# State update in four row groups and mixing units ahead of the scan, in a two-layer hybrid decoder step

## The diff under test

Sample rows of x are written twice, so that a fourth transpose gives a tile with the 64 sample tokens in rows 0 to 63 and again in rows 64 to 127. Group B's own rows are laid out in four groups of 32, and the eight state-update products go to four row groups with a bank each (two of them the banks of the log decays), with a wait for the next step's masked products ahead of them; VectorE adds four blocks of 256 columns in place of two of 512. The sums of the decays of the eight sequences become one product of 256 columns, prepared by one VectorE multiplication. The u and gate units of mixing tiles 2 and 5 are computed between the B and C tiles, the fourth of them in place of 22 of the 26 filling products, and are kept in SBUF by ScalarE until the mixing stage. The u unit of mixing tile 0 stands in the last scan step behind the state read, and its gate unit behind that step. The mixing stage is written out instead of a loop. The diff, cut:

```diff
+N_EARLY = 2 * len(EARLY)
+N_G = 2 * (2 * KF + KD) + 1 + 2 * N_GROUPS + 2 * KI + 3 * KD - N_EARLY + KD + 2 * KD + KD
...
+def early_at(i):
+
+    return U0["bc"] + (4, 6, 8, 12)[i]
+
+
+EARLY_AFTER, EARLY_BANK = (2, 3, 5), (2, 3, 1)
+
+
+def bc_at(c):
+
+    return U0["bc"] + c + min(max(c - N_GROUPS + 1, 0), N_EARLY - 1)
+
...
+def mix_at(k):
+
+    return U0["mix"] + N_EARLY + 4 * k - 2 * sum(e < k for e in EARLY)
...
+        twice = sb("twice", [P, 2, SAMPLE + T])
+        early_row = sb("early_row", [P, T])
...
-        bm = c.take(SEQS, P, rows=SAMPLE)
+        bm = c.take(2, P)
+        xdec = c.take(4, P)
+        dtd = c.take(4, N_HEADS)
+        own_half = c.take(SEQS // 2, rows=SAMPLE)
...
+        own_a = c.take(SEQS, N_HEADS, rows=SAMPLE)
...
+        early = [t_b[:, 2, :], t_b[:, 3, :], c.take(T), early_row[:, :]]
...
+        def update_bank(r, left):
+
+            if r < 2:
+                return kb[2 + r]
+            if left == 0:
+                return (kb[0], gb[Z_BANK])[r - 2]
+            return gb[XS_BANK] if left == 1 and r == 3 else gb[r]
...
+            def evict_early(L, i, bank):
+
+                act.wait_ge(e_full, L * N_EARLY + i + 1)
+                act.activation(early[i], bank[:, 0:T], ACT.Copy).then_inc(e_done, 1)
...
-                for b in range(2):
-                    cols = slice(b * 4 * P, (b + 1) * 4 * P)
-                    ins = dve.tensor_tensor(so[:, cols], so[:, cols], kb[2 + b][:, :], ALU.add)
+                for r in range(4):
+                    b0 = r % 2 * SEQS // 2 + r // 2 * 2
+                    cols = slice(b0 * P, (b0 + 2) * P)
+                    ins = dve.tensor_tensor(so[:, cols], so[:, cols], update_bank(r, left)[:, 0:2 * P], ALU.add)
...
-                        ins = dve.scalar_tensor_tensor(a4[:, c, :, :], rep(dt[:, c, :], 2, 1), -1.0, rep(ea[:, :], 2, 1), ALU.mult, ALU.mult)
-                    ins.then_inc(a4_done, 1)
+                        dve.scalar_tensor_tensor(a4[:, c, :, :], rep(dt[:, c, :], 2, 1), -1.0, rep(ea[:, :], 2, 1), ALU.mult, ALU.mult)
+                    dve.drain()
+                    dve.tensor_tensor(own_a[:, :, :], rep(a4[0:SAMPLE, 0, 0, :], SEQS, 1), rep(con[0:SAMPLE, C_BLK:C_BLK + SEQS], N_HEADS, 2),
+                                      ALU.mult).then_inc(a4_done, 1)
...
+                    if k in EARLY:
+                        i = EARLY.index(k)
+                        dve.wait_ge(e_done, L * N_EARLY + 2 * i + 2)
+                        u_in, gate_in, s_full = early[2 * i], early[2 * i + 1], m + 1
+                    else:
+                        dve.wait_ge(g_full, L * N_G + m + 1)
+                        u_in, gate_in, s_full = gb[U_BANK][:, 0:T], gb[GATE_BANK][:, 0:T], m + 3
...
             def x_token_major(L, t, q):
                 pe.wait_ge(xbc_done, L * NXBC + 2 * N_GROUPS + t + 2)
                 for c, (c0, n) in enumerate(CHUNKS):
-                    ins = pe.transpose(kb[0][:, c * P:(c + 1) * P], xs[:, q, c0:c0 + P], cc(C_ID))
-                ins.then_inc(xt_full, 1)
-
-            def ssd_step(L, t, q, g, first, last):
+                    pe.transpose(kb[0][:, c * P:(c + 1) * P], xs[:, q, SAMPLE + c0:SAMPLE + c0 + P], cc(C_ID))
+                pe.transpose(kb[0][:, 3 * P:4 * P], xs[:, q, 0:P], cc(C_ID)).then_inc(xt_full, 1)
+
+            def mix_unit(L, k, n):
+
+                evicted(L, M0["mix"] + n - 3 if k == 0 else mix_bank_at(max(e for e in range(k) if e not in EARLY)) + n)
+                unit(L, mix_at(k) + n, (mix_at(k) + n) % RING, (U_BANK, GATE_BANK)[n], ahi, alo, 0, True, True)
+
+            def early_unit(L, i, bank):
+
+                u = early_at(i)
+                pe.wait_ge(w_lo, L * UNITS + u + 1)
+                for j in range(UT):
+                    w = slice(j * P, (j + 1) * P)
+                    ins = pe.matmul(bank[:, 0:T], whi[:, u % RING, w], ahi[:, j, :], start=j == 0, stop=False)
+                    if j == 0:
+                        ins.then_inc(w_free, 1)
+                    pe.matmul(bank[:, 0:T], whi[:, u % RING, w], alo[:, j, :], start=False, stop=False)
+                    ins = pe.matmul(bank[:, 0:T], wlo[:, u % RING, w], ahi[:, j, :], start=False, stop=j == UT - 1)
+                ins.then_inc(e_full, 1)
+
+            def ssd_step(L, t, q, g, first, last, left=None):
...
+                if last:
+                    mix_unit(L, 0, 0)
...
+                if last:
+                    pe.wait_ge(y_read, kt + 1)
+                else:
+                    pe.wait_ge(m_done, kt + 2)
+                if left == 1:
+                    pe.wait_ge(xbc_done, L * NXBC + 2 * N_GROUPS + t + 3)
                 half = SAMPLE // 2
-                for b in range(SEQS // 2):
-                    for r in range(2):
+                for b in range(2):
+                    for r in range(4):
                         rows = slice(r * half, (r + 1) * half)
-                        ins = pe.matmul(kb[2 + r][:, b * P:(b + 1) * P], bm[rows, r * SEQS // 2 + b, :], xdec[rows, 0, :], start=True, stop=True)
+                        ins = pe.matmul(update_bank(r, left)[:, b * P:(b + 1) * P], bm[rows, b, :], xdec[rows, 3, :], start=True, stop=True)
...
+                        early_unit(L, 0, kb[EARLY_BANK[0]])
+                    elif c == N_GROUPS:
+                        early_unit(L, 1, kb[EARLY_BANK[1]])
...
+                pe.wait_ge(e_done, L * N_EARLY + 1)
+                early_unit(L, 2, kb[EARLY_BANK[2]])
                 from_bc(N_GROUPS + 2)
+                pe.wait_ge(e_done, L * N_EARLY + 2)
...
-                for b in range(SEQS):
-                    ins = pe.matmul(kb[3][:, 2 * DK + b * N_HEADS:2 * DK + (b + 1) * N_HEADS], con[0:SAMPLE, C_BLK + b:C_BLK + b + 1].broadcast_to([SAMPLE, P]),
-                                    a4[0:SAMPLE, 0, 0, :], start=True, stop=True)
-                ins.then_inc(cum_full, 1)
+                pe.matmul(kb[3][:, 2 * DK:2 * DK + SEQS * N_HEADS], cc(C_ONE, P, SAMPLE), own_a[:, :, :].rearrange("p b h -> p (b h)"),
+                          start=True, stop=True).then_inc(cum_full, 1)
+                pe.wait_ge(e_done, L * N_EARLY + 3)
...
-                fill(10)
+                pe.wait_ge(xbc_done, L * NXBC + 2 * N_GROUPS + 1)
+                early_unit(L, 3, gb[Z_BANK])
                 b_times_c(3)
-                fill(16)
+                fill(4)
...
-                def mix(k, first):
-                    for n, bank in ((0, U_BANK), (1, GATE_BANK)):
-                        room(L, M0["mix"] + 3 * k + n, 3)
-                        unit(L, U0["mix"] + 4 * k + n, slot_of("mix", n), bank, ahi, alo, 0, True, True)
-                    if first:
+                    ssd_step(L, KI - per + j, j % 2, N_GROUPS - 1, j == 0, j == per - 1, per - 1 - j)
+
+
+                for k in range(KD):
+                    at, m = mix_at(k), mix_bank_at(k)
+                    if k not in EARLY:
+                        for n in range(2):
+                            if k + n:
+                                mix_unit(L, k, n)
+                        at, m = at + 2, m + 2
+                    if k == 0:
                         pe.wait_ge(b_done, L * N_B + KF + KI)
                         mean(L, ST_Y)
-                    room(L, M0["mix"] + 3 * k + 2, 3)
+                    evicted(L, M0["mix"] - 1 if k == 0 else mix_bank_at(k) - 1)
                     for n in range(2):
-                        unit(L, U0["mix"] + 4 * k + 2 + n, slot_of("mix", 2 + n), SB_BANK, bhi, blo, UT * n, n == 0, n == 1)
-                        if first and n == 0:
+                        unit(L, at + n, (at + n) % RING, SB_BANK, bhi, blo, UT * n, n == 0, n == 1)
+                        if k == n == 0:
                             spread(L, ST_Y)
-
-                mix(0, True)
-                with pe.Fori(1, KD) as k:
-                    mix(k, False)
```

More of the change, by code:

```diff
@@ L132, in slot_of, with mix_bank_at, stored_at @@
     return (U0[phase] + n) % RING
+def early_at(i):
[5 more added lines that the diff above has]
+    return U0["mix"] + N_EARLY + 4 * k - 2 * sum(e < k for e in EARLY)
+def mix_bank_at(k):
+    return M0["mix"] + 3 * k - 2 * sum(e < k for e in EARLY)
+def stored_at(u):
+    for i in range(N_EARLY):
+        if u == early_at(i):
+            return U0["mix"] + 4 * EARLY[i // 2] + i % 2
+    for c in range(2 * N_GROUPS):
+        if u == bc_at(c):
+            return U0["bc"] + c
+    if u == U0["ssd"] + N_EARLY - 1:
+        return U0["ssd"]
+    if U0["ssd"] + N_EARLY < u < U0["mix"] + N_EARLY:
+        return u - N_EARLY
+    for k in range(KD):
+        if mix_at(k) <= u < mix_at(k + 1):
+            return U0["mix"] + 4 * k + u - mix_at(k) + (2 if k in EARLY else 0)
+    return u
 def z_bank(last):
@@ L355, in build @@
         s_out = sem("y_stored")
+        e_full = sem("early_unit_full")
+        e_done = sem("early_unit_evicted")
+        e_gate = sem("early_gate_scaled")
         def cc(c, n=P, rows=P):
```

(86 more changed lines are left out.)

71 lines of the change are left out of this document (45 added, 26 removed).

## The program it belongs to

```python
proj = h @ prm['w_in'][l]
z, xbc, dt_raw = ...; u, g_ssd, g_pool = ...
xbc = silu(depthwise_causal_conv(full, conv_w, conv_b))
dt = softplus(dt_raw + dt_bias); a_neg = -exp(a_log)
# ssd_scan, by chunks
acum = cumsum(dtc * a_neg)
y_intra = einsum('bcijgr,bcjgrp->bcigrp', cb[..., None] * lmat, xdt)
cs = einsum('bcjgn,bcjgrp->bcgrpn', bc, xdt * decay_end[..., None])
s_next = s * exp(acum[:, :, -1])[..., None, None] + cs        # the state update
y = y_intra + einsum('bcign,bcgrpn->bcigrp', cc, prev) * exp(acum)[..., None]
y = rmsnorm((y + d_skip * xs) * silu(z)); ssd_out = y @ w_ssd_branch
pooled = trailing_means(u) - u; pool_out = (pooled @ w_grp * scale) @ w_pool_branch
merged = sigmoid(g_ssd) * ssd_out + sigmoid(g_pool) * pool_out
out = merged @ w_out
```

## Baseline

| what | value |
| --- | --- |
| median of the runs | 1997.44 us |
| the profiled execution, its own time | 1998.15 us |
| its span | 1996.4 us |
| TensorE busy | 1960.8 us (98%) |
| VectorE, ScalarE, GpSimd busy | 46%, 48%, 62% |
| TensorE's share of the chain that ended last | 87% |
| mean granted clock of the span | 0.99 |
| 288 to 334 us (B and C tiles, decay sums, layer 0): TensorE busy, clock | 44.12 of 46 us, 0.93 |
| 1277 to 1326 us (the same, layer 1) | 46.81 of 49 us, 0.93 |
| 334 to 512 us (the scan, layer 0) | 177.40 of 178 us, 1.00 |
| TensorE's waits for chained states (the product of line 1412), in all | 2.7 us |
| 512 to 550 us (last scan step, first mixing tile, layer 0) | 35.71 of 38 us, 0.91 |

### One profiled run, no edit

One profiled execution on the slowest core, in us unless ns is written; L12 is line 12 of the kernel. 1 busy time (PEld: TensorE's weight loads), 2 busy tenths in 40 slices (PEclk: granted clock), 3 DMA queues, 4 the chain that ended last, 5 costly groups with the idle time before them and its releaser, 6 DMA issues.

```text
span 1996.4 us, 39920 instructions
## 1 busy us (share of the span) xinstructions
PE 1960.8 (98%) x13684; PEld 1911.9 (96%) x13684; DVE 928.1 (46%) x1840; ACT 965.4 (48%) x1714; POOL 1244.4 (62%) x564
## 2 busy tenths in 40 slices
PE   8999999999999999999999999999999999999998
PEld 8999999999899999999999999899999999999997
DVE  4222047888646426221052210678885462364422
ACT  4334357777533444343354333677774334444432
POOL 5666764555566666667766677545555666666675
PEclk9999999999999999999999999999999999999999
DMA  4444433555544443444434444335555444434453
GB/s 172 147 137 153 158 117 110 175 168 173 163 153 148 140 147 111 142 137 157 154 113 144 147 154 158 103 113 175 173 176 164 142 142 147 154 110 147 147 166 113
DMA packets 87707, 292.08 MB, mean 146 GB/s; under 512 B 16336, under 2 KB 17488, under 8 KB 87632
## 3 DMA queue, kind: packets, MB, share of 16 engines
q1 hardware_dynamic: 68544, 249.13, 37.4%
q10 hardware_dynamic: 19088, 41.97, 6.0%
HBM read 269.11 MB, written 21.95 MB: 146 GB/s over the span
## 4 chain that ended last, share of the span: by engine, by line
PE 87%; DVE 5%; ACT 3%; issue 1%; DVEq 1%; DMA 1%; POOL 1%; ACTq 0%; SPq 0%; POOLq 0%
PE gb L1198 23%; PE gb L1202 23%; PE gb L1201 23%; PE gb L1214 2%; PE gb L1217 2%; PE gb L1221 2%; PE kb L1423 2%; DVE alo L833 2%; ACT ahi L516 1%; PE kb L1387 1%; PE kb L1380 1%; DVE x L855 1%; PE kb L1412 1%; POOL wlo L397 1%; PE kb L1405 1%
## 5 line engine op out<-in xcount | busy, mean ns | idle before, releaser
L397 POOL TENSOR_TENSOR wlo<-wraw,whi 128x1024 fp32r<-128x1024 f32 x474 | 1140.5, 2406 | 662.3 <-ACT whi L483 626.2
L1198 PE MATMUL gb<-ahi,whi 128*128 128x336 f32 (+1 forms) x1920 | 615.1, 320 | 5.1 <-ACT bc L583 3.7
L1202 PE MATMUL gb<-ahi,wlo 128*128 128x336 f32 (+1 forms) x1920 | 609.2, 317 | 0.0
L1201 PE MATMUL gb<-alo,whi 128*128 128x336 f32 (+1 forms) x1920 | 608.6, 317 | 0.0
L483 ACT ACTIVATE whi<-wraw 128x1024 fp32r<-128x1024 f32 x469 | 490.0, 1053 | 203.9 <-PE gb L1198 146.2
L1198 PE MATMUL gb<-bhi,whi 128*128 128x336 f32 (+1 forms) x1240 | 391.1, 315 | 1.1 <-DVE blo L1149 0.7
L1201 PE MATMUL gb<-blo,whi 128*128 128x336 f32 (+1 forms) x1240 | 388.9, 314 | 0.0
L1202 PE MATMUL gb<-bhi,wlo 128*128 128x336 f32 (+1 forms) x1240 | 388.9, 314 | 0.0
L1198 PEld LDWEIGHTS gb<-ahi,whi 128*128 128x128 f32 x1920 | 364.3, 190 | 9.3 <-ACT bc L583 5.3
L1201 PEld LDWEIGHTS gb<-alo,whi 128*128 128x128 f32 x1920 | 364.6, 190 | 0.0
L1202 PEld LDWEIGHTS gb<-ahi,wlo 128*128 128x128 f32 x1920 | 363.1, 189 | 0.0
(11 more groups left out here) (210 smaller groups left out, 2358.2 us busy)
## 6 DMA issues: line engine op xcount, KB each, us to landing
wraw<-wts SPq DMA_DIRECT2D x474, 512.0 KB, 3.2
ssm_o<-tail ACTq DMA_DIRECT2D x32, 576.0 KB, 4.1
st<-ssm_in ACTq DMA_DIRECT2D x32, 512.0 KB, 3.3
x<-x_in ACTq DMA_DIRECT2D x2, 672.0 KB, 5.2
pool_o<-tail ACTq DMA_DIRECT2D x2, 540.0 KB, 4.6
y<-fo ACTq DMA_DIRECT2D x4, 256.0 KB, 2.2
tail<-pst_in ACTq DMA_DIRECT2D x2, 480.0 KB, 6.2
cst<-cst_in SPq DMA_DIRECT2D x2, 288.0 KB, 3.7
```

The costliest lines, as they stand in the source:

```text
L397: pool.tensor_tensor(wlo[:, s, :], wraw[:, s, :], whi[:, s, :].bitcast(F32), ALU.subtract).then_inc(w_lo, 1)
L1198: ins = pe.matmul(gb[bank][:, 0:n], whi[:, slot, w], xh, start=first and j == 0, stop=False)
L1201: pe.matmul(gb[bank][:, 0:n], whi[:, slot, w], xl, start=False, stop=False)
L1202: ins = pe.matmul(gb[bank][:, 0:n], wlo[:, slot, w], xh, start=False, stop=last and j == tiles - 1)
```

## A guess before measuring

The prediction took TensorE, busy 98% of the span, to bound the kernel. Its terms, 10.5 + 5.6 + 6 + 3 + 5 + 6 - 9 = 27 us saved, gave 1970 us, with a range of 1956 to 1986 us.

## Measured

Change in run time: +0.85%.

The kernel after the change took 2014.57 us (median of 4 runs, 2010.76 to 2015.52); the kernel before, run beside it, 1997.49 us. The ratio is 1.0085 (95% interval 1.0073 to 1.0097): the change costs 17 us. The profiled execution took 2014.63 us, with a span of 2012.8 us.

A forecast was written before the change was run, and what follows sets the result against it.

The forecast's parts named there:

- 4 us for new waits: Allowance against the gain, for all new waits the changed order would bring: 4 us.
- Four row groups, 0.33 us in each of 32 steps: Scan steps: state update falls from 1.16 to about 0.6 us, less a fourth transpose; 0.33 us counted a step, 10.5 in all.
- VectorE's 0.42 us wait for the x product: Scan steps: VectorE waited about 0.42 us in each, against some 0.25 us more work it would get.
- decay sums 5.6: Ahead of the scan: decay sums fall from 6.6 us in both layers to about 1, saving 5.6 us.
- fills 6: Ahead of the scan: 44 of 52 filling products, worth 6 us, give way to a unit needed anyway.
- idle 3 us: Ahead of the scan: the other early units fill TensorE's idle time, gaining 3 us over both layers.
- At the scan's end, 5 us: Scan's end: the u unit fills TensorE's waits of 3.4 us for state products and 2.7 for chained states; 5 us counted.
- 2 us for a tail covered by less work: Scan's end, a cost: the last step's tail is covered by one unit less, 2 us.
- 3.2 us for banks to be emptied: A cost: where a mixing tile has no units of its own, one bank must be emptied first, 0.8 us four times.
- Clock, 6 us: Ahead of the scan and at its end: clock of 0.93 and 0.91 lost some 3 us each per layer; denser work returns 6 us.
- The named way to be slower: Weights for four row groups go in one by one, 0.13 us a record, giving 2013 us; chance of slower 0.04.

## Afterwards

### Why the prediction was wrong

I forecast 1970 us, 27 us faster; it was 2014.57 us, 17 us slower. The main cause: with four weight units moved ahead of the scan, ScalarE came to make the high part of the first step's z unit only behind the emptying of the last of them. GpSimd works in order and needs that high part for a remainder that stands ahead of the causal maskings of C·B, which the scan's first step needs. GpSimd idled 19.26 us, TensorE waited 3.99 us in each layer and then ran for a while at the lower clock, which made the start of the scan 13.7 us longer over both layers. With nothing altered but GpSimd's order (maskings ahead of that remainder) the kernel took 1998.27 us, 16.3 us less.

**The failed step.** In the prediction's sum, all that the new order could cost elsewhere stood as "4 us for new waits". I had read what TensorE would issue and save, and not what each instruction of ScalarE and GpSimd would then wait for. The start of the scan alone took 13.7 us. A second collision took 9.5 us: at the last change of group one of the three short VectorE writes of B's rows ran behind a GpSimd product and took 2.60 us instead of 0.42. With these writes moved ahead of that product, the kernel took 2006.44 us, 8.1 us less. With both edits it took 1997.19 us, the time before; so the two together are worth the whole loss, though not as a plain sum, and of the 27 us forecast nothing was left: 4.7 us gained around the scan went into a scan that was 5.9 us longer.

**Four row groups, 0.33 us in each of 32 steps.** The mechanism held: the update fell from 1.09 to 0.66 us, and with 0.11 us for the fourth transpose TensorE issues 0.32 us less. But a step takes 12.50 us, as it did before (12.54). The wrong step was to take TensorE's gapless row of instructions for the only limit, and VectorE's 0.42 us wait for the x product for room. A loop wanted about 12.25 us already: ScalarE empties the state products, TensorE reads them, VectorE goes on to the state adds, and ScalarE waits for these before it begins its next step's work. The wider product (0.47 to 0.60 us) and four adds for two (1.19 to 1.32 us) lie on it and made it 12.5. TensorE gives the saving back in the wait for the emptied state products, whose gap grew from 0.55 to 0.81 us. With one 0.50 us VectorE add that is off the loop left out, the step stayed at 12.50 us; with one ScalarE instruction (a weight unit's high part) taken off the loop it fell to 12.27 us, though the kernel took 2008.21 us, as the collision at the changes of group grew; the same edit in the kernel before left its steps at 12.53 us. So 0.25 us a step was there to be had, and the loop held it back. The Trainium skill, page "TensorEngine Tiling (Array Packing)", section "PSUM Bottleneck", says that tiling speeds up TensorE but not the reading out of PSUM, which may then be the limit; this trace agrees in so far as the update became 0.43 us shorter, while the two VectorE operations that read PSUM in the loop (the wider product and the adds) became 0.26 us longer; the limit was the whole loop, and these are a part of it.

**Ahead of the scan: decay sums 5.6, fills 6, idle 3 us.** The first two held in kind: decay sums fell by 4.7 us (6.6 to 1.9) and fills by 5.8 us (7.2 to 1.4). But the stretch, less the 14.8 us a layer of moved units, gained only 3.2 and 2.1 us, 5.3 for 14.6 forecast. The term of 3 us for filled idle time came out the other way: TensorE stood idle there for 1.9 and 2.2 us before the change and for 3.9 us in each layer after it, waiting for remainders of weight units (about 2.4 us a layer) and for the doubled sample rows of x (1.1 us).

**At the scan's end, 5 us, less 2 us for a tail covered by less work and 3.2 us for banks to be emptied.** The last stretch fell by 15.1 us a layer, of which 14.8 are the moved units. The waits that the u unit was to fill (2.3 and 2.4 us) are gone. In their place TensorE waits for a gate unit's remainder (2.2 us in layer 0, 0.5 in layer 1) and for token sums (2.1 and 2.3 us).

**Clock, 6 us.** Ahead of the scan the granted clock rose from 0.91 in both layers to 0.97 and 0.93, and towards its end it was 1.00 in layer 0 (545 to 566 us) and 0.95 in layer 1. But it was 0.81 at the start of the scan and 0.82 at the last change of group, behind the new waits. Where the waits went, the clock came back: with the maskings first it was 1.00 from 341 to 353 us.

**The named way to be slower** (weights for four row groups one by one, 2013 us) gives nearly the measured time, but by chance, as it did not happen: records of different groups start 0.01 us apart and the update is 0.66 us.

### What to carry to other kernels

When work is moved forward, write down for every in-order engine which instruction then stands ahead of which, and ask for each one what it waits for: here GpSimd's order was the old one, but a remainder in it had come to wait for a late instruction of ScalarE, and held up maskings that the next stage began with. Before counting on a saving in a loop, follow the loop through all engines and sum its parts; a wait on one engine is room only if it lies in that loop. Here short operations of VectorE that started beside long ones of GpSimd took up to about six times as long, so a reordering on a third engine (here ScalarE, whose product releases GpSimd) may move the collision rather than remove it.

### What the runs showed of the hardware

- The VectorE products that write B's rows (both operands in SBUF) stood still while GpSimd ran an elementwise product: 0.42 us became 2.60 beside a 2.39 us product of GpSimd, and with ScalarE's high part made earlier in the kernel before, a 1.21 us write became 2.88 us in the median. The Trainium skill, page "SBUF — State Buffer", section "🔬 SBUF: two separate sides", says that GpSimd and a VectorE operation with two inputs in SBUF share a port pair, which the one that starts first holds to its end; the trace agrees, also the other way round: where the write had started 0.80 us ahead, it took 1.22 us and GpSimd's product 2.67 us instead of 2.39.
- Splitting that write made the exposure worse: at the last change of group, as one write of 1.22 us, it had started ahead of GpSimd, while the third of three pieces came to stand behind it.
- Sixteen products of 32 rows by 128 columns took 1.09 us in two row groups and 0.66 us in four, 0.61 of the time and not the half.
- A wait of 3.99 us of TensorE cost about 6 us: with the wait gone the stretch was 11.93 instead of 17.94 us. The granted clock was 0.50 for 6.8 us, from the last 1 us of the wait on.
- The same wait did not always bring the lower clock. At the last change of group TensorE waited 1.8 and then 0.7 us in the change as made, and 1.8 and 0.8 us with the maskings first; the granted clock around it was 0.82 (503 to 522 us) and 1.00 (497 to 516 us), and the step behind it took 14.89 and 12.26 us in layer 0. So the lower clock cost some 2.6 us there; what decides which level follows such a wait, these runs do not show.
